# The first weight unit and x in halves at the head of the queue, and the small steps of the state matrices between the splits

**Profiler page.** How to read it: one execution, slowest core, us unless ns; L and a number is a source line. 1 busy time by engine, 2 the same in 40 slices (tenths; PEclk the granted TensorE clock), 3 DMA queues, 4 the chain that set the end, 5 groups by cost and what they waited for, 6 DMA issues and landing times.

```text
span 1911.5 us, 31815 instructions
## 1 busy us (share of the span) xinstructions
PE 1851.1 (97%) x13410; PEld 1705.4 (89%) x13427; DVE 1285.3 (67%) x1503; ACT 928.1 (49%) x1214; POOL 637.8 (33%) x756
## 2 busy tenths in 40 slices
PE   8999999899999999999999989999999999999999
PEld 7979999899999899988998778998889999778998
DVE  6878776766664777676666856666656665656665
ACT  4355445544434554555444255444654445755443
POOL 6968880486753887010000620000000002420000
PEclk9999999999999999999999899999999999999999
DMA  6546664454444566547556315564446552014553
GB/s 244 188 180 218 220 203 186 160 188 163 158 166 145 177 214 215 210 179 305 180 189 215 123 70 210 212 226 172 152 152 210 199 194 89 23 40 181 190 185 110
DMA packets 54954, 336.35 MB, mean 176 GB/s; under 512 B 7915, under 2 KB 13084, under 8 KB 17948
## 3 DMA queue, kind: packets, MB, share of 16 engines
q1 hardware_dynamic: 45648, 297.51, 43.3%
q10 hardware_dynamic: 5068, 22.13, 3.0%
q0 software_dynamic: 4096, 14.68, 2.2%
HBM read 318.54 MB, written 15.75 MB: 175 GB/s over the span
## 4 chain that ended last, share of the span: by engine, by line
PE 83%; DVE 9%; ACT 5%; issue 2%; POOL 1%; ACTq 0%; DVEq 0%; POOLq 0%
PE psum L508 23%; PE psum L461 13%; PE psum L463 13%; PE psum L462 13%; PE psum L510 12%; DVE w_lo L1953 3%; ACT w_hi L1153 2%; DVE both L1960 1%; ACT both L1153 1%; PE psum L974 1%; PE psum L1094 1%; PE psum L1063 1%; PE psum L936 1%; DVE h L1966 1%; PE psum L924 1%
## 5 line engine op out<-in xcount | busy, mean ns | idle before, releaser
L1953 DVE TENSOR_TENSOR w_lo<-raw,w_hi 128x2048 fp32r<-128x2048 f32 x277 | 652.9, 2359 | 193.4 <-ACT w_hi L1153 190.9
L508 PE MATMUL psum<-both,w_hi 128*128 128x512 f32 x1984 | 707.4, 398 | 11.2 <-DVE both L1960 7.7
L1153 ACT ACTIVATE w_hi<-raw 128x2048 fp32r<-128x2048 f32 x280 | 534.4, 1910 | 174.9 <-PE psum L463 173.7
L510 PE MATMUL psum<-both,w_lo 128*128 128x256 f32 x1984 | 558.7, 282 | 0.0
L461 PE MATMUL psum<-both,w_hi 128*128 128x256 f32 x1600 | 462.0, 289 | 16.8 <-DVE both L1960 10.0
L508 PEld LDWEIGHTS psum<-both,w_hi 128*128 128x128 f32 x1984 | 374.0, 189 | 101.5 <-DVE both L1960 8.8
L463 PE MATMUL psum<-both,w_lo 128*128 128x256 f32 x1600 | 452.2, 283 | 0.0
L462 PE MATMUL psum<-both,w_hi 128*128 128x256 f32 x1600 | 452.1, 283 | 0.0
L510 PEld LDWEIGHTS psum<-both,w_lo 128*128 128x128 f32 x1984 | 374.8, 189 | 0.1
L461 PEld LDWEIGHTS psum<-both,w_hi 128*128 128x128 f32 x1600 | 304.8, 191 | 17.5 <-DVE both L1960 11.7
L462 PEld LDWEIGHTS psum<-both,w_hi 128*128 128x128 f32 x1600 | 305.7, 191 | 0.8 <-issue 0.2
(11 more groups left out here) (402 smaller groups left out, 2491.2 us busy)
## 6 DMA issues: line engine op xcount, KB each, us to landing
raw<-in_weights SPq DMA_DIRECT2D x280, 1024.0 KB, 4.8
table<-tables ACTq DMA_DIRECT2D x8, 1792.0 KB, 8.8
tables<-st POOLq DMA_DIRECT2D x16, 512.0 KB, 4.4
tables<-st POOLq DMA_DIRECT2D x8, 256.0 KB, 5.9
tables<-turns POOLq DMA_DIRECT2D x8, 256.0 KB, 4.4
w<-in_cmp_w ACTq DMA_DIRECT2D x4, 512.0 KB, 5.1
tbl<-in_cmp_w ACTq DMA_DIRECT2D x4, 512.0 KB, 5.0
tbl<-bias_v SPq DMA_DIRECT2D x128, 16.0 KB, 4.8
```

The lines of the kernel that those rows point to most:

```text
L508: nc.tensor.matmul(bank, wh[:, cols], both[x][:, c, 0:2 * SEQ], start=c == 0, stop=False, skip_group_check=True)
L510: return nc.tensor.matmul(bank[:, 0:SEQ], wl[:, cols], x_hi[x][:, c], start=False, stop=c == KC - 1, skip_group_check=True)
L1153: copy = lambda out, in_, **kw: nc.scalar.activation(out, in_, ACT.Copy, **kw)
L1953: tt(w_lo[:, g % RING], raw[:, g % RING], w_hi[:, g % RING].bitcast(F32), ALU.subtract).then_inc(sem["lo_ready"], 1)
```

**Starting point.**

| what | value |
|---|---|
| median of three runs | 1914.34 us (lowest 1912.7) |
| the profiled execution's own time | 1913.27 us |
| its span | 1911.5 us |
| granted TensorE clock, mean | 0.989 |
| TensorE (PE) busy | 1851.1 us, 97% |
| VectorE (DVE) busy | 1285.3 us, 67% |
| ScalarE (ACT) busy | 928.1 us, 49% |
| GpSimd (POOL) busy | 637.8 us, 33% |

**Reference program.**

```python
def rmsnorm(x, g):
    y = x * lax.rsqrt(jnp.mean(x * x, axis=-1, keepdims=True) + RMS_EPS)
    return y * g

def short_conv_mixer(h, w_in, w_conv, w_out):        # h = rmsnorm(x, norm_mix[0])
    gate_b, gate_c, xin = jnp.split(h @ w_in, 3, axis=-1)
    y = gate_b * causal_depthwise_conv(gate_c * xin, w_conv)
    return y @ w_out

# later layer, from weights alone (64 groups x 64 states)
dt = jnp.exp(log_dt)[:, None]
mag = jnp.exp(a_re * dt)
ab_re = mag * jnp.cos(a_im * dt)
ab_im = mag * jnp.sin(a_im * dt)
den = a_re * a_re + a_im * a_im
```

**Change tried.** SyncE now issues all the first loads: half of unit 0, half of x, the other half of unit 0, the other half of x, unit 1, and, once x has landed, unit 2 and the constants and state matrices. ScalarE and VectorE split unit 0 and x in halves in that order. TensorE starts on the first half of unit 0 and x (`first_unit`), and does the norm's sum after the second unit and its broadcast within the third. VectorE's small steps are divided: eleven ahead of the first split, the others behind the splits of units 1 and 2; ScalarE's sines come after its first split in the ring's second turn. The warming matmuls at the start go from 36 to 26. Some semaphores are merged.

```diff
+            sp.dma_start(raw[:, 0, 0:half], A["weights"][0][:, 0:half]).then_inc(sem["first_landed"], 16)
+            sp.dma_start(h[:, 0:KC // 2], h_v[:, 0:KC // 2]).then_inc(sem["x_landed"], 16)
+            sp.dma_start(raw[:, 0, half:], A["weights"][0][:, half:]).then_inc(raw_landed[0], 16)
+            sp.dma_start(h[:, KC // 2:], h_v[:, KC // 2:]).then_inc(sem["h_landed"], 16)
+            sp.dma_start(raw[:, 1], A["weights"][1]).then_inc(raw_landed[1], 16)
+            sp.wait_ge(sem["h_landed"], 16)
+            sp.dma_start(raw[:, 2], A["weights"][2]).then_inc(raw_landed[2], 16)
+            sp.dma_start(con[:], A["con"]).then_inc(sem["con_landed"], 16)
+            sp.dma_start(s5b[:], A["s5b"]).then_inc(sem["misc_landed"], 16)
+            sp.dma_start(c5[:], A["s5c"]).then_inc(sem["misc_landed"], 16)
+            sp.dma_start(p_in[:], A["p"][0].rearrange("(c p) t -> p c t", p=P)).then_inc(sem["p_landed"], 16)
...
+            def first_unit(bank):
+
+                ws = slot(0)
+                nc.tensor.matmul(bank, zero[:, 0:P], zero[:], start=True, stop=False, skip_group_check=True)
+                for c in range(KC):
+                    if c == KC // 2:
+                        pe.wait_ge(sem["lo_ready"], 1)
+                    if c % 2 == 0:
+                        pe.wait_ge(sem["xl_ready"], XBASE[R_IN] + c // 2 + 1)
+                    for m in range(2):
+                        last = exact(bank[:, m * SEQ:(m + 1) * SEQ], wide(ws, c, m),
+                                     (x_hi[0][:, c], x_lo[0][:, c]), False, c == KC - 1)
+                last.then_inc(sem["unit_done"], 1)
...
-            keep_warm(36, XB)
+            keep_warm(26, XB)
...
-            conv_triple(0, 0, 0, True)
+            first_unit(U[0])
+            up_unit(1, 0, 0, U[1])
+            norm_sum(n)
+            up_unit(2, 0, 0, XB, mid=lambda: norm_bcast(n))
...
(ScalarE)
+            act.wait_ge(sem["first_landed"], 16)
+            copy(w_hi[:, 0, 0:half], raw[:, 0, 0:half])
+            act.wait_ge(sem["x_landed"], 16)
+            for m in range(PAIRS // 2):
+                x_high(R_IN, m)
             act.wait_ge(raw_landed[0], 16)
-            copy(w_hi[:, 0], raw[:, 0]).then_inc(sem["hi_ready"], 1)
-            for m in range(1, PAIRS):
+            copy(w_hi[:, 0, half:], raw[:, 0, half:]).then_inc(sem["hi_ready"], 1)
+            act.wait_ge(sem["h_landed"], 16)
+            for m in range(PAIRS // 2, PAIRS):
                 x_high(R_IN, m)
-            for m in range(PAIRS):
-                squares(R_IN, m)
             for g in range(1, RING):
                 act.wait_ge(raw_landed[g], 16)
                 copy(w_hi[:, g], raw[:, g]).then_inc(sem["hi_ready"], 1)
+                for m in range(2 * g - 2, 2 * g):
+                    squares(R_IN, m)
...
(VectorE)
+            dve.wait_ge(sem["xh_ready"], 1)
+            first_split(0, slice(0, UNIT // 2))
+            for m in range(PAIRS // 2):
+                x_low(R_IN, m)
+            dve.wait_ge(sem["hi_ready"], 1)
+            first_split(0, slice(UNIT // 2, UNIT)).then_inc(sem["lo_ready"], 1)
+            for m in range(PAIRS // 2, PAIRS):
+                x_low(R_IN, m)
+            dve.wait_ge(sem["hi_ready"], 2)
+            first_split(1).then_inc(sem["lo_ready"], 1)
...
+            dve.wait_ge(sem["hi_ready"], 3)
+            first_split(2).then_inc(sem["lo_ready"], 1)
+            for _ in range(S5_HALVINGS):
+                link(stt(sm[:, 2], sm[:, 2], 2.0, sm[:, 2], ALU.add, ALU.mult))
```

More of the change, by code:

```diff
@@ L119 @@
 SEM_NAMES = (
-    "con_landed", "vec_landed", "h_landed", "misc_landed", "p_landed", "bias_stored",
-    "tbl_landed", "cmpw_landed", "pos_landed", "wg_landed", "bias_in_landed", "out_stored",
+    "con_landed", "vec_landed", "x_landed", "h_landed", "first_landed", "misc_landed", "p_landed", "bias_stored",
+    "tbl_landed", "cmpw_landed", "wg_landed", "out_stored",
     "hi_ready", "lo_ready", "unit_done",
@@ L158 @@
 S5_R = 31
+S5_ANGLE = 11
 PIECES = 8
@@ L416, in _ @@
         def _(sp):
[L418 to L422, removed]
+            h_v = A["x"].rearrange("(c p) t -> p c t", p=P)
+            half = UNIT // 2
+            sp.dma_start(raw[:, 0, 0:half], A["weights"][0][:, 0:half]).then_inc(sem["first_landed"], 16)
[9 more added lines that the diff above has]
+            sp.dma_start(p_in[:], A["p"][0].rearrange("(c p) t -> p c t", p=P)).then_inc(sem["p_landed"], 16)
             bias_v = A["bias_v"].tensor
@@ L644, in bias_tables @@
             def bias_tables():
-                pe.wait_ge(sem["bias_in_landed"], 32)
+                pe.wait_ge(sem["misc_landed"], 80)
                 pe.wait_ge(sem["rel_ready"], 1)
@@ L740, in _, with conv_triple @@
             pe.wait_ge(sem["fill_done"], 4)
-            keep_warm(36, XB)
+            keep_warm(26, XB)
             n = R_IN
[L744 to L753, removed]
+            def conv_triple(g0, k, j):
+                pe.wait_ge(sem["c_copied"], j)
+                up_unit(g0, k, 0, U[0])
+                pe.wait_ge(sem["v_raw"], j)
+                up_unit(g0 + 1, k, 0, U[1])
+                pe.wait_ge(sem["b_scaled"], j)
                 up_unit(g0 + 2, k, 0, XB)
-            conv_triple(0, 0, 0, True)
+            first_unit(U[0])
+            up_unit(1, 0, 0, U[1])
+            norm_sum(n)
+            up_unit(2, 0, 0, XB, mid=lambda: norm_bcast(n))
             for k in range(0, PAIRS - 1):
-                conv_triple(3, k, k + 1, False)
+                conv_triple(3, k, k + 1)
             pe.wait_ge(sem["c_copied"], PAIRS)
@@ L1337, in ple @@
                 split(g + PAIRS)
-            h_v = A["x"].rearrange("(c p) t -> p c t", p=P)
             act.dma_start(vec[:], A["vec"]).then_inc(sem["vec_landed"], 16)
-            for m in range(PAIRS):
[L1343 to L1346, removed]
             act_fn = nc.scalar.activation
@@ L1349, in _ @@
             act_fn(sm[:, 0], col("ldt", 0, ST), ACT.Exp).then_inc(sem["sm_act"], 1)
-            act.wait_ge(sem["h_landed"], 16 * PAIRS)
-            x_high(R_IN, 0)
+            half = UNIT // 2
+            act.wait_ge(sem["first_landed"], 16)
[3 more added lines that the diff above has]
+                x_high(R_IN, m)
             act.wait_ge(raw_landed[0], 16)
-            copy(w_hi[:, 0], raw[:, 0]).then_inc(sem["hi_ready"], 1)
-            for m in range(1, PAIRS):
+            copy(w_hi[:, 0, half:], raw[:, 0, half:]).then_inc(sem["hi_ready"], 1)
+            act.wait_ge(sem["h_landed"], 16)
+            for m in range(PAIRS // 2, PAIRS):
                 x_high(R_IN, m)
-            for m in range(PAIRS):
-                squares(R_IN, m)
             for g in range(1, RING):
@@ L1360, in _, with unit_circle, conv_triple @@
                 copy(w_hi[:, g], raw[:, g]).then_inc(sem["hi_ready"], 1)
[L1362 to L1369, removed]
+                for m in range(2 * g - 2, 2 * g):
+                    squares(R_IN, m)
+            def unit_circle():
+                act.wait_ge(sem["sm_dve"], S5_ANGLE)
+                act_fn(sm[:, 8], sm[:, 5], ACT.Abs).then_inc(sem["sm_act"], 1)
+                act_fn(e_one[:, :, 1], sm[:, 5], ACT.Sin).then_inc(sem["sm_act"], 1)
+                act.wait_ge(sem["sm_act"], 3)
+                act.wait_ge(sem["fill_done"], 4)
+                act_fn(e_one[:, :, 0], sm[:, 8], ACT.Sin, scale=-1.0, bias=halfpi[:]).then_inc(sem["sm_act"], 1)
+            def conv_triple(g0, k, j, first=False):
                 done(g0, k)
@@ L1372, in conv_triple @@
                 split(g0, k)
+                if first:
+                    unit_circle()
                 split(g0 + 1, k)
+                if first:
+                    norm(R_IN)
                 act.wait_ge(sem["y_ready"], j + 1)
@@ L1376, in conv_triple @@
                 split(g0 + 2, k)
-            norm(R_IN)
-            conv_triple(0, 0, 0)
+            conv_triple(0, 0, 0, True)
             for k in range(0, PAIRS - 1):
@@ L1386, in _ @@
                 act.wait_ge(stored[b], 160)
-            act.dma_start(posi[:], A["positions"].partition_broadcast(P)).then_inc(sem["pos_landed"], 16)
+            act.dma_start(posi[:], A["positions"].partition_broadcast(P)).then_inc(sem["misc_landed"], 16)
             ple(0, R_MLP0, R_PLE0)
@@ L1538, in _ @@
                 split(BASE["glu"] + m)
-            act.dma_start(oh[:], A["onehot"]).then_inc(sem["bias_in_landed"], 16)
-            act.dma_start(rel[0:NBUCKET], A["rel_bias"]).then_inc(sem["bias_in_landed"], 16)
+            act.dma_start(oh[:], A["onehot"]).then_inc(sem["misc_landed"], 16)
+            act.dma_start(rel[0:NBUCKET], A["rel_bias"]).then_inc(sem["misc_landed"], 16)
             ffn(1, R_FFN1, R_GLU)
@@ L2112, in ffn @@
                 if f == 1:
-                    dve.wait_ge(sem["bias_in_landed"], 32)
+                    dve.wait_ge(sem["misc_landed"], 80)
                     dve.memset(rel[NBUCKET:NBUCKET + 1], NEG).then_inc(sem["rel_ready"], 1)
```

(45 more changed lines are left out.)

**Predicted.** The prediction took TensorE to bound the kernel over the whole span: 7.0 + 2.6 - 1.0 = 8.6 us, less about 0.5 for VectorE, net 8 us from 1914. It predicted 1905.5 us, range 1902 to 1910.

**Effect.** Change in run time: -0.15%.

The changed kernel takes 1912.28 us in the median of 20 runs (1907.01 to 1913.1), the kernel before 1912.99 us in the median of 20. The ratio is 0.9985, 95% interval 0.9978 to 0.9991: faster by 2.9 us (1.7 to 4.2), where 8 were forecast. The medians lie only 0.7 us apart, because the times of the changed kernel fall in two groups, seven at 1907.0 to 1908.1 us and eleven at 1912.2 to 1913.1; the ratio takes in all of them (means of 1910.5 and 1913.2 us, one run of the kernel before at 7420.76 us left aside). The profiled execution took 1912.34 us, its span is 1910.5 us, 1.0 us under that of before.

The account below looks back on a forecast made before the run.

Parts of the forecast that it names:

- TensorE's start: At the kernel's start, TensorE's first product would begin near 10.7 us in place of 17.72, 7.0 us earlier.
- the clock stay high: After TensorE's first product, the clock would no longer fall to 0.50; 27 matmuls would save 2.6 us.
- 1 us of waits inside the first unit: On TensorE in the first unit, waits for the second half's split would cost about 1 us.
- the forecast's sum: TensorE's saving at the start: 7.0 + 2.6 - 1.0 = 8.6 us.
- VectorE's following: In the convolution, VectorE, with the same splits and taps, must follow the earlier TensorE; expected cost about 0.5 us.
- what the start saves stays saved: Over the whole span TensorE bounds the kernel, so the start's saving lasts unless VectorE is late in the convolution.
- The rival: In the convolution, full VectorE and GpSimd push splits back by all the gain and 2 us more: 1916 us; no separate chance.

**Why the prediction was wrong, and what of it was right.**

**The direction and TensorE's start were right.** The forecast let the first product start near 10.7 us, 7.0 us earlier; it started at 10.73. It let the clock stay high; the granted clock is 1.00 through the first unit, where before it was 0.50 for 5.9 us. It charged 1 us of waits inside the first unit, and there were none. TensorE ends that unit 9.8 us ahead, against 8.6 in the forecast's sum. That the start fits to 0.03 us is in part luck: ScalarE's first copy began at 6.13 us and not near 6.8, and VectorE's first split began at 8.66 us straight behind its own eleven small steps, not when ScalarE was ready. Two slips in the sum are small: the windows of the kernel before give 0.219 and 0.114 us for a matmul at the two clocks (27 in 5.9 us, 56 in 6.4), so 2.8 us for 27 of them and not 2.6, and a net of 8.1 from 1914.3 us is 1906.2 and not 1905.5.

**The step that failed is the one that charged half a microsecond for VectorE's following.** TensorE's 9.8 us became 2.9 us (1.7 to 4.2) of the whole, against a forecast of 8, a time of 1905.5 us and a range of 1902 to 1910; the measured median is 1912.28. The convolution alone took 6 to 7 us of the head start in place of 0.5: at its end VectorE is 2.9 us ahead in one execution and 3.7 in another. The main cause: in the convolution of the changed kernel VectorE sets the pace, not TensorE, whose waits behind its first product grew from 4.4 to 9.1 us. With its own small steps and a late transfer VectorE could be ahead by only 6.1 us at the end of the first triple of units. GpSimd, which slows it where the two meet and whose work did not start earlier with it, took 2.5 to 3.3 us of that in the next three triples.

- *9.8 to 6.1.* The first norm's variance reaches VectorE at 26.42 us, only 0.8 us earlier than before (27.26). It was not TensorE that held it: its sum starts at 22.64 us, 3.6 earlier than before, and takes 0.95 us. VectorE comes to it only behind the split of unit 2 and seven small steps; with the twenty small steps behind the splits left out it took the variance up at 24.06 us, after waiting 3.75 us for TensorE. What lies behind it up to the scaling of the first triple took 15.7 us before, with waits of 2.61 and 1.70 us among it, and takes 10.5 now. Those waits were most of what there was to close. Taking TensorE's second wait (1.41 us) away by moving thirteen small steps left the scaling at 36.9 us, within 0.1. Leaving twenty small steps out brought 0.8 us, requesting 1.25 MB of other inputs later 0.2 us, and both together 2.8 us (34.14 us, 8.9 ahead of the kernel before): VectorE's list and ScalarE's copies behind a late transfer were two bounds side by side. Unit 3 was copied only at 23.92 us, with that megabyte and a quarter asked for ahead of it, and at 19.50 us without.
- *6.1 to 2.8 or 3.5.* From the first triple's scaling to the fourth's VectorE needs 52.2 us before (95.14 less 42.99) and 55.5 and 54.7 us in two executions of the changed kernel. One of them loses 2.5 us of its lead in the second triple, where TensorE waits 3.7 us for unit 7, the other 1.8 in the fourth. GpSimd's work on the state matrices starts at 28.0 us in the changed kernel and at 28.2 before, while VectorE is 6.1 us ahead, so the two meet at other steps. In both kernels GpSimd was then held back until VectorE was through with the second triple, which let its work start 5.9 us earlier in the changed kernel, as far as VectorE was ahead. VectorE's stretch in the second triple, from its first split to the scaling, took 8.2 us in both (with GpSimd at work it takes 12.1 us before and 14.8 or 13.6 after). The third and fourth triples, with GpSimd at work again, took 18.5 and 19.4 us in both, and the lead was still 5.9 us at the first add to the residual (96.83 against 102.77). So it is GpSimd that costs the time, and it costs more in the changed kernel because its work stayed where it was while VectorE's moved; these are single executions. The other sign is that when GpSimd's matrices started 4.5 us later, because their inputs were requested later (which also let unit 3 land earlier), the way from first to fourth scaling took 52.0 us, the lead at the residual was 6.3 us, and the span 1905.4 us.
- *From there to the end.* Here a second step of the forecast failed, that what the start saves stays saved. The first profiled execution is 2.9 us ahead at the first add to the residual, 4.1 at the first of the state-space layer's products with the tables (1064.8 against 1068.9), and only 1.2 after the last of them. This stage, untouched by the change, took 40.0 us before, 42.9 and 38.4 us in two executions of the changed kernel; in the first the clock is 0.50 from 1065 to 1075 us, in the second it is back at 1.00 by 1070, and its waits are 0.8 us shorter (7.8 against 8.6). Later the second lost 3 us of its 6.2, with a mean clock of 0.86 from 1560 to 1610 us where the kernel before has 0.93. So single times of one kernel can differ by microseconds whatever the convolution did; that this makes the two groups at 1907 and 1912 us is likely and not shown, as no execution of the unedited kernel near 1907 us was profiled. With GpSimd held back in both kernels, the 5.9 us at the residual were 3.9 us of the span. It was not tried whether a kernel without the waits in those stages keeps the lead.

**The rival was named, but sized wrongly.** It said that VectorE and GpSimd are too full in the convolution, and gave it 2 us more than all the gain. The mechanism was real and took 2.5 to 3.3 us. It belonged into the sum, not into the tail: in the profile before, the six taps of a triple take 5.7 us in the second triple and 2.6 in the fourth, and that spread could be read ahead.

The Trainium skill says in "SBUF — State Buffer", section "Who interferes with whom", that a VectorE instruction with two inputs in SBUF contends with a GpSimd instruction that reads SBUF, that VectorE's modes with two ports contend with GpSimd as well, and that whoever issues first has the shared ports for the whole instruction while the other blocks. The traces agree: VectorE's product of one input in SBUF and one in PSUM took 0.68 us in every triple, while the taps, with GpSimd at work, took between 2.6 and 7.7 us. More numbers are in the last section.

**What to carry to other kernels.**

When the engine that is busiest starts earlier, follow the next engine's list from landmark to landmark (here the norm, and each triple's scaling) and count only the waits that can close on it; the lead beyond that turns into waits elsewhere. Ask of each further engine whether its work moves along: a lead is lost where one engine runs ahead of another that it shares memory with, and was kept here when both moved by the same time. Where two engines meet on shared memory, take a step's time from the crowded stretch it will run in, and try moving the work of the one with slack (here GpSimd's matrices, by the order of the requests) before trimming the other; here that gave the largest lead at the residual, 6.3 us, though in the median of ten runs it is not told apart from the unedited kernel. A gain of a few microseconds early in a program can be smaller than what the clock does later behind the same waits (here a lead of 2.9 us, and a stage that took 4.5 us more in one execution than in another), so compare many runs and read the lead at landmarks.

**What the hardware showed that I had not expected.**

**A short VectorE step waits out a GpSimd operation, and the other way round.** From GpSimd's timeline of the changed kernel:

```profile
18.69 2.77 POOL L1730 TENSOR_TENSOR ssum<-ssum,sq 128x512 f32<-128x512 f32 x2 [0.74 <-ACT sq L1199]
...
27.98 2.15 POOL L1761 TENSOR_TENSOR a<-mag,e_one 128x32 f32<-128x32 f32 x1 [0.62 <-issue]
```

During the first of these, VectorE's 128x32 steps at 18.91 and 20.33 take 1.16 us, where their neighbours take 0.18. During VectorE's 2.28 us split from 27.74 on, GpSimd's 128x32 operation takes 2.15 us, where the like of it takes 0.23 to 0.26. So the cost of a meeting is here what is left of the other's operation, not a share of one's own: twenty small steps that had run in 4.4 us alone took 7.4 us (5.9 and 1.5) between the splits, three of them 1.16 to 1.27 us each.

**The clock after the same wait is not the same in two executions.** In the changed kernel TensorE waits 1.4 us until 25 us; in one execution the granted clock then is 0.50 from 26 to 28 us (12 matmuls in 2 us), in the other 1.00 (19 matmuls):

```profile
26.00:28.00 2.00, 2.00 (x19) 2.00 (x18) 1.09 (x5) 1.94 (x5) 0.71 (x1) 1.00 0.80 299
```

The two levels are 1.2 and 2.4 GHz. The Trainium skill says in "TensorE: Matmul & The Clock Gate", section "The HAM clock gate", that the number of slow matmuls varies between runs of one kernel; the traces agree, and here the stage with the table products takes 42.9 us in one execution and 38.4 in the other, 0.8 us of which is waiting.
